# Sparse attention and pooling interleaved with the second input projection

**Trace summary.** How to read it: one execution, slowest core, us unless ns; L and a number is a source line. 1 busy time by engine, 2 the same in 40 slices (tenths; PEclk the granted TensorE clock), 3 DMA queues, 4 the chain that set the end, 5 groups by cost and what they waited for, 6 DMA issues and landing times.

```text
span 2618.3 us, 32162 instructions
## 1 busy us (share of the span) xinstructions
PE 2524.6 (96%) x12102; PEld 2196.0 (84%) x12102; DVE 1575.2 (60%) x1965; ACT 1210.9 (46%) x1516; POOL 60.3 (2%) x54
## 2 busy tenths in 40 slices
PE   8999979999999999999999978999989999999998
PEld 7888868888888888888888855888778888888886
DVE  6555776665656556675555456677465555555556
ACT  6444454544444444454444434465554444444443
POOL 1000240000000000000000000000000000000000
PEclk9999989999999999999999999999999999999999
DMA  9666406665656566566666411675456666665663
GB/s 370 213 201 200 132 1 225 187 199 196 205 192 202 188 203 200 186 208 196 205 205 197 120 64 64 194 277 195 144 178 204 196 205 194 206 193 193 205 201 122
DMA packets 249028, 488.58 MB, mean 187 GB/s; under 512 B 16488, under 2 KB 17768, under 8 KB 248184
## 3 DMA queue, kind: packets, MB, share of 16 engines
q1 hardware_dynamic: 240576, 470.42, 55.8%
q0 software_dynamic: 3024, 11.67, 1.2%
q10 hardware_dynamic: 5352, 5.46, 0.6%
HBM read 485.42 MB, written 2.10 MB: 186 GB/s over the span
## 4 chain that ended last, share of the span: by engine, by line
PE 91%; DVE 4%; ACT 3%; issue 1%; DMA 1%; ACTq 0%; SPq 0%; DVEq 0%
PE ps_a L2143 23%; PE ps_a L2144 23%; PE ps_a L2145 23%; PE ps_b L2145 5%; PE ps_b L2143 5%; PE ps_b L2144 5%; ACT prob L1001 1%; DMA raw<-in_w_mem_kv 1%; PE ps_b L2449 1%; PE ps_b L2208 1%; DVE wlo L1219 1%; PE ps_b L2540 0%; PE ps_a L2572 0%; PE ps_a L2548 0%; ACT whi L554 0%
## 5 line engine op out<-in xcount | busy, mean ns | idle before, releaser
L1219 DVE TENSOR_TENSOR wlo<-raw,whi 128x1024 fp32r<-128x1024 f32 x880 | 1068.4, 1223 | 741.1 <-ACT whi L554 740.1
L554 ACT CAST whi<-raw 128x1024 fp32r<-128x1024 f32 (+1 forms) x884 | 916.5, 1045 | 1062.1 <-PE ps_a L2145 827.9
L2143 PE MATMUL ps_a<-whi,xhi 128*128 128x512 f32 x2016 | 769.9, 382 | 11.7 <-DVE wlo L1219 6.3
L2144 PE MATMUL ps_a<-wlo,xhi 128*128 128x512 f32 x2016 | 766.1, 380 | 0.0
L2145 PE MATMUL ps_a<-whi,xlo 128*128 128x512 f32 x2016 | 766.0, 380 | 0.0
L2143 PEld LDWEIGHTS ps_a<-whi,xhi 128*128 128x128 f32 x2016 | 382.5, 190 | 68.7 <-issue 7.6
L2145 PEld LDWEIGHTS ps_a<-whi,xlo 128*128 128x128 f32 x2016 | 382.2, 190 | 54.8
L2144 PEld LDWEIGHTS ps_a<-wlo,xhi 128*128 128x128 f32 x2016 | 382.6, 190 | 53.5
L2143 PE MATMUL ps_a<-whi,x2hi 128*128 128x512 f32 x640 | 245.4, 384 | 12.4 <-DVE wlo L1219 12.4
L2144 PE MATMUL ps_a<-wlo,x2hi 128*128 128x512 f32 x640 | 243.1, 380 | 0.0
L2145 PE MATMUL ps_a<-whi,x2lo 128*128 128x512 f32 x640 | 243.1, 380 | 0.0
(11 more groups left out here) (335 smaller groups left out, 2008.3 us busy)
## 6 DMA issues: line engine op xcount, KB each, us to landing
raw<-in_w_in SPq DMA_DIRECT2D x108, 1024.0 KB, 5.3
raw<-in_w_up SPq DMA_DIRECT2D x108, 1024.0 KB, 5.3
raw<-in_w_down SPq DMA_DIRECT2D x108, 1024.0 KB, 5.1
raw<-in_w_gate SPq DMA_DIRECT2D x44, 1024.0 KB, 5.2
raw<-in_w_out SPq DMA_DIRECT2D x16, 1024.0 KB, 5.1
raw<-in_w_mix_out SPq DMA_DIRECT2D x16, 1024.0 KB, 7.0
raw<-in_w_br_attn SPq DMA_DIRECT2D x8, 1024.0 KB, 5.3
raw<-in_w_br_pool SPq DMA_DIRECT2D x8, 1024.0 KB, 5.0
```

Source lines behind the costliest of these rows:

```text
L554: return nc.scalar.copy(o, i)
L1219: return V.tensor_tensor(wlo[:, q % 4], raw[:, c % SLOTS, 2 * j:2 * j + 2], whi[:, q % 4].bitcast(F32), ALU.subtract).then_inc(lo_done, 1)
L2143: mm(o, x0, m0, start=first and j == 0, stop=False)
L2144: mm(o, x0, m1, start=False, stop=False)
```

**Starting point.**

- median of 3 runs: 2621.78 us (2619.46 to 2623.28)
- span of the profiled execution: 2618.3 us
- PE busy: 2524.6 us (96%)
- DVE busy: 1575.2 us (60%)
- ACT busy: 1210.9 us (46%)
- chain that ended last: PE 91%, DVE 4%, ACT 3%, issue 1%, DMA 1%

**Reference program.**

```python
h = rms_norm_2(x, ln_mix_pre)
z = h @ w_in                         # 256 x 2048 @ 2048 x 7728
q, kv, nsa_gl, u, merge_logits = split(z)   # 1024, 1536, 48, 1024, 4096 columns
...
# attention: 16 heads of 64, 4 groups of keys and values, 3 branches
kc, vc = compress_kv(k_cmp_raw, ...), compress_kv(v_cmp_raw, ...)   # 15 tokens: window + pe, matmul, gelu, matmul
o_c = masked_softmax(q kc + bias) vc
o_s = masked_softmax(q k_sel + bias) v_sel    # at 256 tokens: all blocks chosen, causal
o_w = masked_softmax(q k_win + bias) v_win    # causal
a = gate_c * o_c + gate_s * o_s + gate_w * o_w
# pooling mixer: per group of 256 channels
p = ((trailing mean of u over 2, 4, 8 or 16 tokens) - u) @ w_pool[g] * pool_scale
...
g_a, g_p = split(sigmoid(merge_logits))
y = (g_a * (a @ w_br_attn) + g_p * (p @ w_br_pool)) @ w_mix_out
```

**Change tried.** The host permutes the columns of `w_in_2`, so that the projection yields keys and values first (the six kinds in the order 0, 1, 2, 4, 3, 5), then q with heads reordered (so that the two heads of a step lie in neighbouring groups of keys), then gates, u and merge logits; rows of `w_br_attn_2` and the bias follow the same order. The tail of 48 columns now comes ahead of the last tile. The former section is cut into pieces, each tied to a numbered half of the projection: a function `sparse(n)` on each of PE, ACT and DVE does the pieces that stand behind half n, in the fourteen tiles that were loops before and are unrolled now. The pieces use PSUM banks 4 to 7 alone, with one buffer for the logits, and columns of `proj2` that are not written yet or not needed any more. The two 1 MB weights of the compression, the bands and `w_pool` have their own memory. The diagonal matrices go away: DVE multiplies the probabilities in place, one head and branch at a time, and PE transposes them with the identity. The product with the values writes each head to its own 64 rows of PSUM, with 64 columns of weights, where it had 128 columns of doubled values before. Two of the four key and value kinds are no longer doubled for the transposes. The split of the results into `xhi` and `xlo` follows the halves of the last tile and of the first branch tile, and the sigmoid of the merge logits is done in eight pieces during the branch projections.

```diff
@@ -54,11 +54,14 @@
 NSA_H, NSA_G, HD2 = 16, 4, 64
-NQ, NKV, NGL = 0, 1024, 2560
+KIND_ORDER = (0, 1, 2, 4, 3, 5)
+NK, NV, NQ, NGL = 0, 1024, 1536, 2560
+HEAD_ORDER = [8 * j + 4 * t + i for j in range(2) for i in range(4) for t in range(2)]
 NU = NGL + 3 * NSA_H
...
+LAST2 = 8 * (T2 - 1)
...
@@ -291,19 +298,15 @@
...
-        special0 = None
         for name, tiles, chunks in (("memkv", 2, 4), ("in1", T1, 4), ("tail1", 1, 1), ("wout", 4, 4),
-                                    ("mlp", 16, 8), ("in2", T2, 4), ("tail2", 1, 1), ("special", 4, 1), ("br", 8, 2),
+                                    ("mlp", 16, 8), ("in2", T2 - 1, 4), ("tail2", 1, 1), ("in2b", 1, 4), ("br", 8, 2),
...
-            looped("in2", T2 // 2)
-            linear("in2", T2 - 1, T2)
+            linear("in2", 0, 2)
+            sp.wait_ge(pe_half, seg["in2"][1] + 4)
+            for kv in range(2):
+                sp.dma_start(cw1[kv][:], a["cmp_w1_2"][0, kv].rearrange("(l p) n -> p l n", p=P)).then_inc(cw1_loaded[kv], 16)
+            linear("in2", 2, 6)
+            sp.wait_ge(ns["hid"], 1)
+            sp.dma_start(band[:].rearrange("p b w s -> p (b w s)"), c_bands).then_inc(band_loaded, 16)
+            sp.dma_start(wpool[:].rearrange("p g k n -> p (g k) n"),
+                         a["w_pool_2"][0].rearrange("g (k p) n -> p (g k) n", p=P)).then_inc(wpool_loaded, 16)
+            linear("in2", 6, T2 - 1)
             tail("tail2", a["w_in_2"][0], T2 * NT, TAIL2)
-            for s in range(4):
...
-                flat = slot.rearrange("p k n -> p (k n)")
-                if s < 2:
-                    sp.dma_start(flat.rearrange("p (l n) -> p l n", n=P),
...
+            c0 = seg["in2b"][0]
+            for k in range(4):
+                load(c0 + k, rows(w1["in2"], k * CK * P, CK * P, (T2 - 1) * NT))
...
                         ins = nc.scalar.activation(p, p, ACT.Exp, bias=s_bneg[:, y:y + 1], accum_out=s_bsum[:, y:y + 1])
                 ins.then_inc(nb["exp"], 1)
-            for t in range(2):
-                branch_exps(0, t)
+            def sparse(n):
+                if n == 14:
...
+                    for kv in range(2):
+                        for b in range(SB):
+                            ins = copy(kdup[:, b, kv], kv_rows(b, kv).unsqueeze(2).to_broadcast([P, NSA_G, 2, HD2]))
+                    ins.then_inc(ns["dup"], 1)
...
+                if n == 46:
+                    act.wait_ge(ns["t1"], 1)
+                    for m in range(2):
+                        nc.scalar.activation(nqt[:, 4 * m:4 * m + 4].rearrange("p x s -> p (x s)"), ps_b[:, m * 1024:(m + 1) * 1024],
+                                             ACT.Copy, scale=HD2 ** -0.5).then_inc(ns["t1s"], 1)
+                if n == 51:
+                    act.wait_ge(ns["sub"], 1)
+                    nc.scalar.activation(pc[:], pc[:], ACT.Exp).then_inc(ns["exp"], 1)
...
+                for t in range(2):
+                    x = pair_at(n, 5 + t)
+                    if x is not None:
+                        branch_exps(x, t)
+                x = pair_at(n, 8)
+                if x is not None:
+                    act.wait_ge(nb["pt"], 2 * x + 1)
+                    if x:
+                        act.wait_ge(nb["pv"], x)
+                    copy(probt[0][:], ps_b[:, 0:768]).then_inc(nb["pt_act"], 1)
+            def branch_split(g):
+                act.wait_ge(pe_half, seg["in2b"][1] + g + 1)
+                if g < 4:
+                    act.wait_ge(nb["y"], 2 * g + 2)
+                    src = att_o[:, 2 * g:2 * g + 2]
+                else:
+                    act.wait_ge(ns["pooled"], 2)
+                    src = yt[g // 2 - 2][:, 2 * (g % 2):2 * (g % 2) + 2]
+                copy(xhi[:, 2 * g:2 * g + 2], src).then_inc(nb["hi"], 1)
...
+            def gate_of(t):
+                act.wait_ge(evicted, seg["tail2"][2] if t < 5 else seg["br"][2])
+                v = proj2[:, :, NM + (t % 2) * D + t // 2 * NT:NM + (t % 2) * D + (t // 2 + 1) * NT]
+                nc.scalar.activation(v, v, ACT.Sigmoid).then_inc(merge_gate, 1)
+            c0, q0, _ = seg["in2"]
+            for n in range(8, LAST2):
+                hi(q0 + n, chunk=c0 + n // 2)
+                sparse(n)
+            for k in range(2):
+                hi(q0 + LAST2 + k, chunk=seg["tail2"][0], kn_=TAIL2)
+                sparse(LAST2 + k)
+            for k in range(8):
+                hi(q0 + LAST2 + 2 + k, chunk=seg["in2b"][0] + k // 2)
+                sparse(LAST2 + 2 + k)
+                if k >= 4:
...
-                V.tensor_tensor(diag[:, x % 2], ident.unsqueeze(1).to_broadcast([P, 8, P]),
-                                s_bco[:, y:y + 8].unsqueeze(2).to_broadcast([P, 8, P]), ALU.mult).then_inc(nb["diag"], 1)
...
+                for t in range(2):
+                    for r in range(2):
+                        for b in range(SB):
+                            y = branch_row(x, t, r, b)
+                            p = branch_prob(t, r, b)
+                            ins = V.tensor_scalar(p, p, s_bco[:, y:y + 1], None, ALU.mult)
+                    ins.then_inc(nb["scaled"], 1)
...
+                x = pair_at(n, 10)
+                if x is not None:
+                    dve.wait_ge(nb["pv"], x + 1)
+                    if 0 < x < 7:
+                        dve.wait_ge(nb["logits"], 2 * (x + 1) + 1)
+                    V.tensor_tensor(att_o[:, x], head_out_ps(), att_o[:, x], ALU.add).then_inc(nb["y"], 1)
+                x = pair_at(n, 8)
+                if x is not None:
+                    dve.wait_ge(nb["pt"], 2 * x + 2)
+                    V.tensor_copy(probt[1][:], ps_b[:, 1024:1792]).then_inc(nb["pt_dve"], 1)
+                x = pair_at(n, 6)
+                if x is not None:
+                    weights(x)
+                x = pair_at(n, 4)
+                if x is not None:
+                    branch_maxima(x)
+            def branch_split(g):
+                dve.wait_ge(nb["hi"], g + 1)
+                src = att_o[:, 2 * g:2 * g + 2] if g < 4 else yt[g // 2 - 2][:, 2 * (g % 2):2 * (g % 2) + 2]
+                V.tensor_tensor(xlo[:, 2 * g:2 * g + 2], src, xhi[:, 2 * g:2 * g + 2].bitcast(F32), ALU.subtract).then_inc(nb["lo"], 1)
...
+            for n in range(8, LAST2):
+                lo(q0 + n, chunk=c0 + n // 2)
+                if n % 8 == 2:
+                    dve.wait_ge(pe_half, q0 + n - 2)
+                    in2_out(n // 8 - 1, t0 + n // 8 - 1)
+                sparse(n)
...
+            in2_out(T2 - 2, tt - 1)
+            for k in range(8):
+                lo(qb + k, chunk=cb + k // 2)
+                sparse(LAST2 + 2 + k)
...
+                if k >= 4:
+                    branch_split(k - 4)
...
+            for k in range(4):
                 lo(q0 + k, chunk=c0 + k // 2)
...
+                if k == 2:
+                    dve.wait_ge(pe_half, qb + 8)
+                    in2_out(T2 - 1, tb)
+                branch_split(4 + k)
...
+            def branch_turn(x):
+                for t in range(2):
+                    pe.wait_ge(nb["scaled"], 2 * x + t + 1)
+                    for r in range(2):
                         for b in range(SB):
                             for k in range(b + 1):
-                                c = r * 512 + t * S + b * P if k == 0 else 1024 + r * 512 + t * P
-                                ins = mm(ps[:, c:c + P], branch_prob(x, t, r, b)[:, k * P:(k + 1) * P],
-                                         diag[:, x % 2, 4 * t + 2 * r + b], start=True, stop=True)
+                                c = t * 1024 + (r * S + b * P if k == 0 else 512 + r * P)
+                                ins = nc.tensor.transpose(ps_b[:, c:c + P], branch_prob(t, r, b)[:, k * P:(k + 1) * P], ident)
                     ins.then_inc(nb["pt"], 1)
-                if x == 0:
-                    pe.wait_ge(ns["vdup"], 1)
-                o = ps[:, 0:512]
+            def branch_pv(x):
+                pe.wait_ge(nb["pt_act"], x + 1)
+                pe.wait_ge(nb["pt_dve"], x + 1)
+                if x:
+                    pe.wait_ge(nb["y"], x)
+                o = head_out_ps()
                 for r in range(2):
-                    pe.wait_ge(nb["pt_act"], 2 * x + r + 1)
-                    pe.wait_ge(nb["pt_dve"], 2 * x + r + 1)
-                    v0, v1 = (vdup[:, k, r, x // 2].rearrange("p x d -> p (x d)") for k in range(2))
-                    mm(o, v0, probt[:, x % 2, r * 768:r * 768 + 512], start=r == 0, stop=False)
-                    ins = mm(o.rearrange("p (t s) -> p t s", t=2)[:, :, P:S], v1,
-                             probt[:, x % 2, r * 768 + 512:(r + 1) * 768].rearrange("p (t s) -> p t s", t=2),
-                             start=False, stop=r == 1)
+                    for k in range(2):
+                        for t in range(2):
+                            col = NV + r * 256 + (2 * (x // 4) + t) * HD2
+                            rows_ = slice(t * HD2, (t + 1) * HD2)
```

(241 more changed lines are left out.)

323 lines of the change are left out of this document (135 added, 188 removed).

**Estimate beforehand.** PE was taken to bound the kernel before and after the change. Gains of 31 (idle), 10 (clock), 4 (transposes, bursts) and 4 (product), less 10 (new waits), gave 39 us, so 2583 us, range 2560 to 2608.

**After the run.** New time over old: 0.9829, so faster.

The changed kernel takes 2573.84 us (2573.1 to 2577.28) against 2620.62 us before: a ratio of 0.9829, with a 95% interval from 0.9816 to 0.9842. The profiled executions differ by 46.8 us (2618.3 and 2571.5). The prediction was 2583 us, with a range from 2560 to 2608: a gain of 39 us was forecast, 47 came. The first products of the branch projections are scaled by DVE from 1582.0 us on, where that was 1629.7 before, so the gain is made ahead of them.

A forecast was written before the change was run, and what follows sets the result against it.

The forecast's parts named there:

- idle of the section goes: In the section behind the projection, PE's idle time between matmuls and vector work disappears: 31 us gained.
- PE waits for scaled probabilities: From a pair's logits to its turning, PE waits 1.3 us for each of eight pairs, a cost of 10 us.
- clock: In the section, about 22 us ran at half speed; at full speed among dense halves some 10 us go.
- product with the values: With 64 columns for each head, two heads may run side by side, saving up to half; 4 us taken.
- eight transposes fewer, ends of bursts: In the section's PE work, eight transposes fewer and the shared ends of bursts give about 4 us.

**Why the prediction was right, and where its terms were off.**

**Main cause.** The gain of 46.8 us comes about by spreading the section over the halves of the projection; the two local edits without it gain nothing. With the same two local edits (scaling in place with plain transposes, the product by 64 columns) put into the old section, and the section left in one piece, the kernel took 2629.2 us, 8.5 us more than before; spread, it took 2573.8. The spreading acts in three ways. PE no longer idles through the chains of the attention, as the next halves of the projection stand behind each piece. The pieces run at the full clock: in the section the granted clock had been 0.92 on average, and among the dense halves it is 1.00 in the 100 us with five of the pairs. And cuts in PE's own work become time. In the section left in one piece, both cuts together raised PE's waits for ACT's copies from 12.4 to 19.8 us and lowered the clock over 79 us with the pairs from 1.00 to 0.67. By the sum below, the two cuts make 20.7 us of the gain once the section is spread. The spread kernel with both old forms was not run, so that share is worked out from the traces; one part of it was measured, as the product head by head took 7.1 us more. The smaller parts of the change (two kinds of keys and values no longer doubled, the split and the sigmoid in pieces) were not run apart.

**The sum, as forecast and as measured.** The measured column is worked out from the two traces, over the stretch from the first tile of the projection to the branch projections.

| term | forecast, us | measured, us | from |
|---|---|---|---|
| idle of the section goes | 31 | 30.9 | PE busy 105.6 of 136.5 us before |
| PE waits for scaled probabilities | -10 | -5.8 | four waits, the longest 2.4 us |
| clock | 10 | 10.1 | the same four products: 11.9 to 7.3, 9.2 to 7.1, 9.2 to 7.1, 5.0 to 3.7 us |
| product with the values | 4 | 9.0 | (2.58 - 1.45) x 8 |
| turning by transposes | 0 | 11.7 | (2.69 - 1.23) x 8 |
| eight transposes fewer, ends of bursts | 4 | 1.0 | 8 of 0.12 us; the ends of bursts were not measured |
| seven small loads on ACT | 0 | -11.8 | gap of 9.1 us, then 12 matmuls at half clock in 5.3 us, not 2.6 |
| sum | 39 | 45.1 | profiled executions: 46.8 |

The terms for the turning and the product are eight times one pair's difference, and 1.7 us is left over; the ends of bursts may be part of it.

**Idle time and clock.** Both were read from the section of the kernel before, and both went as said: of 388.8 us from the first tile to the branch projections, PE is idle 15.0 us, and the two waits of 5.8 and 9.1 us make up all but 0.1 us of that. The clock's share is checked by work that is the same before and after: the 64 instructions of the compression's first product took 11.9 us in the section, at least 8 us of that at a granted clock of 0.50, and take 7.3 us between dense halves.

**The waits between DVE, ACT and PE.** The prediction counted a chain of about 11.5 us for each pair against 10 us of dense matmuls and charged 1.3 us for each of eight pairs. PE waited at four of the eight, 5.8 us in all. These four are the ones in which DVE also scales a finished tile out of PSUM (1.41 us) ahead of the maxima or the weights; without it the chain runs from 1494.8 us, the first logits matmul, to 1505.3, the start of the scaling, and PE comes to the turning at 1506.7 without a wait. At the four, the mean wait was 1.45 us, near the charge; at the other four there was none, and the term measured 5.8 us and not 10.

**The product with the values.** That two heads of 64 output rows might share PE was named, with an upper bound of half of 18 us, but only 4 us taken. They do share it: with the heads one after the other, and nothing else changed, the kernel took 7.1 us more. The term was 9 us, from 2.58 to 1.45 us for each of eight pairs.

**The turning: the step that was left out.** The prediction's sum has no term for replacing the matmuls with a diagonal matrix by transposes. But a float32 matmul is two instructions here and a transpose one: 192 instructions became 96, and the turning of a pair fell from 2.69 to 1.23 us. Both counts stand in the trace of the kernel before: its transposes are 16 instructions in 1.9 us for 16 calls, its diagonal matmuls 24 for 12 calls. This miss is 11.7 us, one of the two largest.

**The loads: the other step left out.** The seven small DMA issues had cost nothing, as they stood where ACT was free. The change moved them to the head of the projection, into the stream of the engine that rounds the weights, next to two 1 MB loads in short runs. ACT stood 11.4 us, PE 9.1, and the clock behind the gap was at half speed for 5.3 us of PE's work, a cost of 9.1 + 2.7 = 11.8 us. With GpSimd as the issuer the kernel took 2566.4 us, and its profiled execution, with 1.6 us of the wait left, was 10.6 us shorter; with the large loads a tile later it took 2565.5 us. That this miss and that of the turning cancel is luck: with the loads' miss alone the gain would have been about 35 us, with the turning's alone about 59 us, and it was 46.8 us for a forecast of 39.

**What stays open.** Which property of the emptier section lowers the clock was not settled: in 79 us with the pairs it fell to 0.89 with a shorter product, to 0.91 with transposes, to 0.67 with both, and each of these leaves PE idle for longer. Idle time alone does not tell them apart, as PE is idle 28.2 us of the 79 both at 0.91 and at 0.67. Nor was the turning moved one half later, which might take away the remaining 5.8 us.

**What to carry to other kernels.**

A section bound by chains between engines is best spent inside a stretch that PE bounds: what it then costs is mainly its PE work at full clock, and here savings on PE counted only then. Before an edit is moved, look at all that stands in the instruction streams it moves into: DMA issues that were free beside an idle engine cost time on one that feeds PE (9.1 us of PE's for 11.4 us of issues here, 2.1 for 4.5), and they took longer beside other DMAs of short runs. Count instructions for each call in the rows, not only columns: it tells a float32 matmul (two) from a transpose (one).

**What the runs showed of the hardware.**

- Less work on PE went with a lower clock: in the stretch with the pairs, PE busy 58.0 of 79 us had a granted clock of 1.00, 54.0 us had 0.89, 50.8 us had 0.91 with transposes alone and 0.67 with both edits (2.4 GHz is 1.00 and 1.2 GHz is 0.50 here). By the medians the kernels with these cuts were no faster (the shorter product) or 5.6 and 8.5 us slower.
- Two products of 64 output rows each ran side by side on PE when their instructions alternated (1.45 us for a pair of heads), and mostly one after the other when they did not (2.16 us), against 2.58 us for the form with 128 columns.
- The same seven DMA issues on ACT took 4.5 us behind the projection, 4.5 us beside the projection's own loads (DMA share 0.59), and 11.4 us while 2 MB in 512-byte runs were being loaded by SP.
